# Square sums spread by 64x64 corners into two PSUM banks, and a filter layer padded from 33 to 64 rows

## The edit

The spread in the feed-forward blocks multiplies only the two 64x64 corners on the diagonal of each block of `diag`: the corner of partitions 0 to 63 goes to bank 0 of `psB`, that of partitions 64 to 127 to bank 1, with 64 rows of the ones as weights. The logarithm reads both banks and puts the 256 values in order. The mixers' spread stays as it was under a name of its own. The filter network's features and first weights are padded with zeros to 64 rows; the weights' zeros are one more small transfer per layer.

```diff
-    c["feats"] = np.concatenate([tt, np.cos(ang), -np.sin(ang)], 1).T.astype(np.float32).copy()
+    c["feats"] = np.concatenate([tt, np.cos(ang), -np.sin(ang), np.zeros((L, HID - EMB))], 1).T.astype(np.float32).copy()
...
-        featsT = at("featsT", 99.0, [EMB, L])
+        featsT = at("featsT", 99.0, [HID, L])
...
-        NPAR1, NPAR2 = 20, 14
+        NPAR1, NPAR2 = 21, 14
...
                     param(fw[0:EMB, 0, :], layer(ins["hy_f_w1"], l))
+                    param(fw[EMB:HID, 0, :], ins["c_feats"][EMB:HID, 0:HID])
...
                 act.wait_ge(root_mm[st].sem, root_mm[st].due(l, f + 1 + st))
-                A(root_row[:, :], psB[:, 0, 0:L], ACT.Ln, scale=1.0 / D, bias=eps)
+                A(root_row[:, :].rearrange("p (r h n) -> p r h n", r=RB, h=2),
+                  psB[:, 0:2, 0:P].rearrange("p h (r n) -> p r h n", r=RB), ACT.Ln, scale=1.0 / D, bias=eps)
...
-            def root_across(st, l, n, bank=0):
+            def root_across(st, l, n):
 
                 pe.wait_ge(root_diag[st].sem, root_diag[st].due(l, n + 1))
                 for rb in range(RB):
-                    ins_ = M(psB[:, bank, rb * P:(rb + 1) * P], ones, diag[:, rb, :], start=True, stop=True)
+                    for h, r in enumerate((slice(0, BL), slice(BL, P))):
+                        ins_ = M(psB[:, h, rb * BL:(rb + 1) * BL], ones[r, :], diag[r, rb, r], start=True, stop=True)
                 ins_.then_inc(root_mm[st].sem, 1)
+
+            def root_across_mixer(l):
+
+                pe.wait_ge(root_diag[1].sem, root_diag[1].due(l, 1))
+                for rb in range(RB):
+                    ins_ = M(psB[:, 1, rb * P:(rb + 1) * P], ones, diag[:, rb, :], start=True, stop=True)
+                ins_.then_inc(root_mm[1].sem, 1)
...
-                n, rhs = (EMB, featsT[:, :]) if k == 0 else (HID, hdn[:, 1:L + 1])
-                M(psB[:, 3, 0:L], fw[0:n, k:k + 2, :].rearrange("p a b -> p (a b)"), rhs, start=True, stop=True)\
+                rhs = featsT[:, :] if k == 0 else hdn[:, 1:L + 1]
+                M(psB[:, 3, 0:L], fw[:, k:k + 2, :].rearrange("p a b -> p (a b)"), rhs, start=True, stop=True)\
                     .then_inc(s1["mlp_mm"].sem, 1)
...
-                        root_across(1, l, 0, bank=1)
+                        root_across_mixer(l)
```

## What the kernel has to compute

```python
def _rmsnorm(x, w):
    y = x * lax.rsqrt(jnp.mean(x * x, axis=-1, keepdims=True) + RMS_EPS)
    return y * w

x = x + 0.5 * _swiglu(_rmsnorm(x, ffn1_norm[i]), w_gate[i], w_up[i], w_down[i])   # D = 1024, D_FF = 2816

feats = jnp.concatenate([t, jnp.cos(ang), -jnp.sin(ang)], axis=-1)   # (256, 33)
hdn = jnp.sin(fr * (feats @ w1 + b1))                                # 64 hidden; then w2, w3
```

## Baseline

| what | before |
|---|---|
| time, median of 3 runs | 2003.07 us (2001.96 to 2004.06) |
| time of the profiled execution | 2003.63 us |
| its span | 2001.8 us |
| TensorE matmul, busy | 1952.0 us (98%) |
| GpSimd, busy | 1490.9 us (74%) |
| ScalarE, busy | 1038.0 us (52%) |
| VectorE, busy | 961.5 us (48%) |
| product matmuls in the chain that ended last | 11% + 11% + 11% (psA), 5% + 5% + 5% (psB) |

### One profiled run, no edit

How to read it: one execution, slowest core, us unless ns; L and a number is a source line. 1 busy time by engine, 2 the same in 40 slices (tenths; PEclk the granted TensorE clock), 3 DMA queues, 4 the chain that set the end, 5 groups by cost and what they waited for, 6 DMA issues and landing times.

```text
span 2001.8 us, 37005 instructions
## 1 busy us (share of the span) xinstructions
PE 1952.0 (98%) x15763; PEld 1798.5 (90%) x15763; DVE 961.5 (48%) x1605; ACT 1038.0 (52%) x1551; POOL 1490.9 (74%) x652
## 2 busy tenths in 40 slices
PE   7999999999999999999999999999999999999998
PEld 7998787989989998778899989999999899999997
DVE  4660767434204550777343304845586028356750
ACT  5443456564446443446464537456644474656542
POOL 6789454559887889446378887768799977687896
PEclk9999999999999999999999999999999999999999
DMA  6756332146555756333145565545555655455553
GB/s 223 245 180 210 106 119 92 45 127 191 189 196 174 235 173 207 103 108 106 45 128 190 189 235 164 169 148 179 177 190 192 204 158 166 148 191 168 192 191 125
DMA packets 250966, 329.11 MB, mean 164 GB/s; under 512 B 9008, under 2 KB 225586, under 8 KB 250418
## 3 DMA queue, kind: packets, MB, share of 16 engines
q1 hardware_dynamic: 250802, 326.73, 50.0%
HBM read 325.66 MB, written 1.05 MB: 163 GB/s over the span
## 4 chain that ended last, share of the span: by engine, by line
PE 57%; DVE 4%; ACT 2%; issue 1%; POOL 0%; DVEq 0%; ACTq 0%
PE psA L410 11%; PE psA L411 11%; PE psA L412 11%; PE psB L410 5%; PE psB L412 5%; PE psB L411 5%; DVE qkvT L1258 1%; PE psB L2113 0%; PE psA L2123 0%; PE psA L2125 0%; DVE small L1533 0%; PE psB L1943 0%; PE psA L1904 0%; ACT xT_hi L619 0%; PE psB L2288 0%
## 5 line engine op out<-in xcount | busy, mean ns | idle before, releaser
L1022 POOL TENSOR_TENSOR w_lo<-raw,w_hi 128x1024 fp32r<-128x1024 f32 x600 | 1455.7, 2444 | 490.7 <-ACT w_hi L597 489.6
L410 PE MATMUL psA<-xT_hi,w_lo 128*128 128x256 f32 x3168 | 896.0, 283 | 8.8 <-POOL w_lo L1022 4.9
L411 PE MATMUL psA<-xT_lo,w_hi 128*128 128x256 f32 x3168 | 883.6, 279 | 0.0
L412 PE MATMUL psA<-xT_hi,w_hi 128*128 128x256 f32 x3168 | 883.5, 279 | 0.0
L597 ACT ACTIVATE w_hi<-raw 128x1024 fp32r<-128x1024 f32 x600 | 630.3, 1052 | 359.7 <-PE psB L412 237.6
L410 PEld LDWEIGHTS psA<-xT_hi,w_lo 128*128 128x128 f32 x3168 | 598.7, 189 | 23.1 <-issue 11.8
L412 PEld LDWEIGHTS psA<-xT_hi,w_hi 128*128 128x128 f32 x3168 | 597.9, 189 | 0.0
L411 PEld LDWEIGHTS psA<-xT_lo,w_hi 128*128 128x128 f32 x3168 | 595.3, 188 | 2.5 <-issue 2.4
L1168 DVE TENSOR_TENSOR hT_lo<-hfull,hT_hi 128x256 fp32r<-128x256 f32 x132 | 221.9, 1713 | 2.1 <-ACT hT_hi L730 1.1
L410 PE MATMUL psB<-w_hi,hT_lo 128*128 128x512 f32 x528 | 205.6, 389 | 1.4 <-issue 1.4
L412 PE MATMUL psB<-w_hi,hT_hi 128*128 128x512 f32 x528 | 205.5, 389 | 0.0
(11 more groups left out here) (446 smaller groups left out, 2317.3 us busy)
## 6 DMA issues: line engine op xcount, KB each, us to landing
raw<-in_w_in SPq DMA_DIRECT2D x78, 1024.0 KB, 5.1
raw<-in_ffn_w_gate SPq DMA_DIRECT2D x44, 1024.0 KB, 5.2
raw<-in_ffn_w_up SPq DMA_DIRECT2D x44, 1024.0 KB, 5.2
raw<-in_ffn_w_down SPq DMA_DIRECT2D x44, 1024.0 KB, 4.9
raw<-in_w_ffn_in SPq DMA_DIRECT2D x44, 1024.0 KB, 4.9
raw<-in_w_ffn_out SPq DMA_DIRECT2D x22, 1024.0 KB, 4.8
raw<-in_w_out SPq DMA_DIRECT2D x16, 1024.0 KB, 4.8
raw<-in_w_branch_da SPq DMA_DIRECT2D x4, 1024.0 KB, 4.8
```

The source lines that it names most:

```text
L410: nc.tensor.matmul(o, a_lo, b_hi, start=start, stop=False, skip_group_check=skip)
L411: nc.tensor.matmul(o, a_hi, b_lo, start=False, stop=False, skip_group_check=skip)
L412: return nc.tensor.matmul(o, a_hi, b_hi, start=False, stop=stop, skip_group_check=skip)
L1022: nc.gpsimd.tensor_tensor(split_half(w_lo, n, kind), raw_half(n, kind), split_half(w_hi, n, kind).bitcast(F32), ALU.subtract)\
```

## A guess before measuring

TensorE, busy for 98% of the span, was taken to bound the kernel. Spread instructions out and in were about level, and switching rows added about 1 us over six blocks; forecast 2003.7 us, range 2001.0 to 2006.5.

## On the chip

About level: a run takes 0.20% more time than it did.

The changed kernel took 2006.64 us (median of 20 runs, 2002.73 to 2010.11) against 2003.03 us for the kernel before (20 runs, 2000.65 to 2005.42). The ratio is 1.0020, with a 95% interval of 1.0013 to 1.0027: 2.6 to 5.4 us slower. The forecast was 2003.7 us with a range of 2001.0 to 2006.5.

What follows compares the result with a forecast made beforehand.

Steps and rivals of the forecast that it cites:

- TensorE bounds the kernel: Whole kernel: TensorE busy for 98% of the span; the change acts in its matmul stream, mainly in six feed-forward blocks.
- the eight 64x64 instructions take about as long as the four: Feed-forward spread: eight added at 0.060 us each, 0.48 us, against 0.46 us for the four removed.
- the switch between 128 and 64 rows costs 0.1 to 0.2 us a block: At the spread, going to 64 rows and back: about 1 us for six blocks, from a 0.21 us step where 0.11 is usual.
- the sum is about level and gives 2003.7 us: Six spreads: 0.48 us in for 0.46 out each, about 1 us for switching; time 2003.7 us.
- at worst the two halves don't overlap and each edge costs 0.2 us, 0.8 us a block: Strongest way to slower, at the spread: full 0.11 us steps, 2008 us; slower by over 0.2% had chance 0.06.
- the padded filter layer, its transfer, the second bank and the logarithm don't matter: Filter network and ScalarE: 428 ns with 33 or 64 rows, one small transfer issue, same 256 values read; nothing moves.
- a block's time is the sum of its steps: Feed-forward blocks: the spread's stretch was priced from single steps, with 0.11 us per product matmul, leaving 0.46 us a block.

## Looking back

### Why the prediction was wrong

**That TensorE bounds the kernel and that the change acts in its stream: right.** TensorE is busy for 98% before and after, and the six feed-forward blocks' gate and up products, from the spread on, differ by 3.0 us between the two profiled executions, as much as the spans.

**That the eight 64x64 instructions take about as long as the four: right, nearly.** They lie within 0.66 us from first start to last end, the four within 0.60. The two row halves run side by side (they start 7 ns apart), but a pair of halves follows the next at 0.11 us or more, the step of one 128-row instruction, so the halving saved nothing.

**That the switch between 128 and 64 rows costs 0.1 to 0.2 us a block: this is the term that was mis-sized.** The mechanism was named and is right; it costs 0.34 us, of which 0.28 lie at the two edges and 0.06 between the pairs. From the last product ahead of the spread to the second product behind it are 209 + 813 ns with the corners and 118 + 567 ns with full rows. The 813 ns stretch stands, to within 4 ns, in all 18 blocks of the three traces with the corners (the changed kernel twice, and once with its filter layer put back to 33 rows). With full rows and everything else of the change in place it went back to 0.57 us in five of six blocks. Six blocks make 2.0 us in place of the forecast 1. A lone pair of 64-row matmuls, put 60 times into the kernel before, cost 0.57 us each. The forecast had read the switch from the 0.21 us step behind the old spread, which is a step between two kinds of matmul that both use all rows; nothing in it was a change of rows. A better row stood in the same trace: the second stack's mixers put 64-row matmuls into the product stream, with steps of 206 ns in and 202 ns out, where the spread has 118 and 31. That prices the two edges at 0.26 us. The Trainium skill has the rule, without a price: its page "TensorEngine Tiling (Array Packing)", section Tiling Modes, says that "Changing tiling mode (not just tile) drains the TensorE". The longer steps at both edges fit it; the ends of matmuls in the trace are modelled, so that the engine runs empty there isn't shown.

**That the sum is about level and gives 2003.7 us: not what its own terms give.** The time before (2003.07 us), the spread out and in at equal price, and 1 us for the switch make 2004.1; 2003.7 goes with the low end of the switch. With the measured 2.0 us the sum is about 2005, inside the stated range. So the switch alone doesn't carry the time out of it.

**That at worst the two halves don't overlap and each edge costs 0.2 us, 0.8 us a block: wrong on the overlap.** The halves do overlap. The edges took 0.09 us more going in and 0.17 us more coming out.

**That the padded filter layer, its transfer, the second bank and the logarithm don't matter: right as far as the runs can tell.** The first layer took 428 ns with 33 rows and with 64. The padding alone ran at 0.9997 of the time before (0.9987 to 1.0006). The logarithm went from 452 to 454 ns. Padding with two banks and full rows ran at 1.0010 (0.9999 to 1.0021), which leaves room for up to 4 us that no stretch of its trace shows.

**That a block's time is the sum of its steps, with one step of 0.11 us per product matmul: wrong, and it made the range too narrow.** The product matmuls run at 113.3 or 117.8 ns, and a pace nearly always holds until something breaks the stream. The trace of before shows both, 148 and 143 of one line in windows of 50 us. A block of about 1,000 steps is worth up to 4.5 us by its pace, more than the whole spread. In the traces that were taken the corners go with other paces than full rows do. In the changed kernel's first trace and in its repeat the second stack's two blocks came to the spread slow and stayed slow, at 119.84 us each. With full rows (three traces: the kernel before, that kernel with the padding, and with the padding and both banks) these blocks took 116.68 to 117.45 us, and where they came in slow, with the padding alone, the spread let them go fast. Where they came in fast, with the corners but without the padding, they took 117.35 us. It goes both ways: the second block of the first layer took 114.98 and 115.01 us with corners when it came in slow, 119.01 when it came in fast, and 118.9 to 119.1 with full rows. Over all six blocks the three traces with corners took 718.1, 725.4 and 729.0 us, those with full rows 722.4 to 723.9.

**The main cause of the measured outcome** is the switch of TensorE between 128-row and 64-row matmuls, to 64 and back in each of the six blocks: 0.34 us a block, 2.0 us of the 3.6. In the traces this is shown; in the times it can only just be seen. The first measurement (1.0020), the corners without the padding (1.0003) and the changed kernel once more (1.0009), weighted by their intervals and taken as independent, give 1.0013, within 0.0005, or 2.6 us, 1.6 to 3.6; full rows with two banks and the padding alone give 1.0003, within 0.0007. The three differ among themselves by more than their intervals suggest, and the first one's, 2.6 to 5.4 us, doesn't reach down to 2.0. The remaining 1.6 us of the first measurement are not shown to belong to the change, and without them the time would have been inside the range, as it was in the repeat (2005.19 us). The pace can make them, and in the profiled execution two drops of the granted clock took part, but runs of one and the same changed kernel lie between 2001.6 and 2010.1 us. What decides in which pace a block arrives stayed open.

### What to carry to other kernels

A matmul of half the rows put alone into a stream of full ones pays the switch on both edges (here 0.57 us for one pair, and for four pairs 0.34 us more than for full rows), so for as few as these the full array with zeros in it was cheaper. To price such a switch, look in the trace for a place where the stream already changes rows, and read the steps in and out there. Before forecasting a change of a microsecond or two, take the start-to-start step of the main stream in several stretches of the trace: if there are two, the range has to hold the swing between them, and a single trace on each side can't show whose the difference is.

### What the runs showed that was not expected

- Two paces of one and the same matmul stream: steps of 113.3 and 117.8 ns, durations of 276 and 281 ns, at full granted clock in both (1.00 from 1440 to 1460 us before and after).
- In the kernel before, the step from products of 256 columns into a matmul of 64 rows or fewer took 205 to 211 ns (21 places), into one of 117 or 128 rows 114 to 121 ns (45 places without a wait).
- What breaks the stream seems to set the pace: with 60 pairs of small matmuls in it, the fast share of steps rose from 43 to 67%, and 34 us of added work cost 17.
- Two row halves into two banks run side by side (7 ns apart), but from pair to pair are 0.11 us or more, the step of one full instruction in f32.
- Behind a wait of 2.55 us for weights TensorE was granted half its clock for 3.4 us, at a cost of 1.5 us; behind one of 2.2 us in the trace of before it was not.
